# Two mixture-of-experts layers: blocks of 96 rows in units of three in place of blocks of 128 rows in units of four

## What was changed

Blocks hold 96 rows: a first part of 64 (`LOW`) as before and a second part of 32 (`REST`), whose matmuls have 32 stationary columns and 256 streamed columns, four of them side by side in the array. The loop takes three blocks in a turn (`UNIT`), with 54 blocks at most. The number of turns is rounded to the nearest integer from (extra blocks)/3 + 11, so 0 or 1 extra block makes 33 blocks, 2 to 4 make 36. Gate-up weights, down weights, gathered rows, turned rows and results have three buffers each. All three of both kinds of weights are asked for at the start of `route`. In the loop the gate-up weights of block n+1 are asked for ahead of the down weights of block n. The router's tiles are allocated in an order that lets the turned rows be freed before the expert weights are allocated. The scatter writes half rows for the first part and quarter rows for the second.

```diff
-NBLK = PAIRS // P + NE
-QUAD = 4
+LOW, REST = 64, 32
+CAP = LOW + REST
+UNIT = 3
+NBLK = (PAIRS // CAP + NE) // UNIT * UNIT + UNIT
...
 class Routing
-        self.xg = [g.sb(ctx, f"{tag}_xg{u}", [P, D]) for u in range(2)]
+        self.gate4 = g.sb(ctx, f"{tag}_gate4", [P, D // 4])
+        self.xg = [g.sb(ctx, f"{tag}_xg{u}", [P, D]) for u in range(UNIT)]
...
 def route
-            ts(r.full[:, :], pk[64:65, 0:NBLK], 0.5, None, ALU.is_gt)
+            ts(r.full[:, :], pk[LOW:LOW + 1, 0:NBLK], 0.5, None, ALU.is_gt)
...
-                ts(usf[:, i:i + 1], cum[0:1, NE - 1:NE], 1.0 / QUAD, NE / QUAD + 0.375 - i, ALU.mult, ALU.add)
+                ts(usf[:, i:i + 1], cum[0:1, NE - 1:NE], 1.0 / UNIT, (NE + 1) / UNIT - i, ALU.mult, ALU.add)
...
 class ExpertWeights
-        self.gu = [g.sb(ctx, f"{tag}_gu{u}", [P, 2, KD, FF]) for u in range(self.AHEAD)]
-        self.d = [g.sb(ctx, f"{tag}_d{u}", [P, FF // P, D]) for u in range(2)]
+        self.gu = [g.sb(ctx, f"{tag}_gu{u}", [P, 2, KD, FF]) for u in range(UNIT)]
+        self.d = [g.sb(ctx, f"{tag}_d{u}", [P, FF // P, D]) for u in range(UNIT)]
...
     def first_loads(self, sp):
-        self.load_gu(sp, 0, 0)
-        self.load_gu(sp, 1, 1)
-        self.load_d(sp, 0, 0)
-        self.load_gu(sp, 2, 2)
+        for u in range(UNIT):
+            self.load_gu(sp, u, u)
+            self.load_d(sp, u, u)
...
 def experts, the sync engine
-                for u in range(QUAD):
-                    load_gu(m, u, now[u])
-                    if u < QUAD - 1:
-                        load_d(m - 1, u + 1, old[u])
-                    else:
-                        load_d(m, 0, now[0])
+                for u in range(UNIT + 1):
+                    if u < UNIT:
+                        sp.wait_ge(S["gu_a"], m * UNIT + (u - UNIT + 1))
+                        sp.wait_ge(S["gu_b"], m * UNIT + (u - UNIT + 1))
+                        ew.load_gu(sp, u, now[u])
+                    if u:
+                        sp.wait_ge(S["down_a"], m * UNIT + (u - UNIT))
+                        sp.wait_ge(S["down_b"], m * UNIT + (u - UNIT))
+                        ew.load_d(sp, u - 1, now[u - 1])
...
 TensorE: the turned rows
-                        mm = pe.transpose(px[half][:, j * P:(j + 1) * P], xg[b][:, kk:D:KD], g.ident[:, :])
+                        mm = pe.transpose(px[half][:, j * CAP:(j + 1) * CAP], xg[u][0:CAP, kk:D:KD],
+                                          g.ident[0:CAP, 0:CAP])
...
+            def gate_up_rest(u):
+                for kk in range(KD):
+                    for c in range(2):
+                        for h in range(2):
+                            q, f = 2 * c + h, h * FH + c * FQ
+                            mm = pe.matmul(pgu[1][q * REST:(q + 1) * REST, 0:2 * FQ], xT[u][:, kk, LOW:CAP],
+                                           ew.gu[u][:, :, kk, f:f + FQ], start=(kk == 0),
+                                           stop=(kk == KD - 1), skip_group_check=True)
+                return mm
...
+            def down_rest(u):
+                for k in range(KF):
+                    for q in range(4):
+                        mm = pe.matmul(pd[1][q * REST:(q + 1) * REST, 0:DQ], hidT_rest[:, k % 2, k // 2, :],
+                                       ew.d[u][:, k, q * DQ:(q + 1) * DQ], start=(k == 0), stop=(k == KF - 1),
+                                       skip_group_check=True)
+                return mm
```

More of the change, by code:

```diff
@@ L151, in constants @@
         tok_i = g.sb(ctx, "tok_i", [P, NT], I32)
+        last = g.sb(ctx, "last_quarter", [P, 1])
         counted, = g.sems(ctx, "c", "counted")
@@ L2242, in _ @@
                                stop=True, skip_group_check=True)
+            for c in range(4):
+                mm = pe.matmul(pgate4[c * REST:(c + 1) * REST, 0:D // 4], g.ones[:, 0:REST], diag[:, 2 * c:2 * c + 2, :],
+                               start=True, stop=True, skip_group_check=True)
             mm.then_inc(S["gated"], 1)
@@ L2248, in _ @@
             pe.wait_ge(S["paired"], 1)
[L2249 to L2252, removed]
+            for c in range(2):
+                pe.matmul(pl[c * LOW:(c + 1) * LOW, 0:NBLK], g.ident[:, 0:LOW], pairf[:, :], start=True, stop=True,
+                          skip_group_check=True)
+            for c in range(4):
+                mm = pe.matmul(pl[c * REST:(c + 1) * REST, NBLK:2 * NBLK], g.ident[:, LOW:CAP], pairf[:, :], start=True,
+                               stop=True, skip_group_check=True)
             mm.then_inc(S["dealt"], 1)
@@ L2260, in _ @@
             act.activation(ex[:, :], ex[:, :], ACT.Exp).then_inc(S["dexp"], 1)
-            for b in range(2):
+            for b in range(UNIT):
                 act.activation(r.xg[b][:, :], bc(g.ones[:, 0:1], [P, D]), ACT.Copy, scale=0.0).then_inc(S["blanked"], 1)
@@ L2428, in experts, with units_used, unit_last @@
         S = dict(zip(names, g.sems(ctx, tag, *names)))
-        pairs = {n: g.sems(ctx, tag, n + "0", n + "1") for n in "idxd didxd stored".split()}
-        pairs["x_in"] = r.x_in
+        slots = {n: g.sems(ctx, tag, *[f"{n}{u}" for u in range(UNIT)]) for n in "idxd didxd stored".split()}
+        slots["x_in"] = r.x_in
         block = g.stage(ctx)
[L2434 to L2438, removed]
+        def units_used(eng):
+            return eng.value_load(r.used[0:1, 0:1], min_val=-(-NE // UNIT), max_val=UNITS)
+        def unit_last(eng):
+            return eng.value_load(r.used[0:1, 1:2], min_val=-(-NE // UNIT) - 1, max_val=UNITS - 1)
         def reach(eng, sem, value):
@@ L2443, in reach @@
                 eng.wait_ge(sem, value)
[L2445 to L2451, removed]
+        expert = r.expert[:, :].rearrange("a (m u) -> a m u", u=UNIT)
+        full = r.full[:, :].rearrange("a (m u) -> a m u", u=UNIT)
         @block.sync
         def _(sp):
[L2455 to L2469, removed]
-                for u in range(QUAD):
-                    load_gu(m, u, now[u])
-                    if u < QUAD - 1:
-                        load_d(m - 1, u + 1, old[u])
-                    else:
-                        load_d(m, 0, now[0])
[L2476 to L2479, removed]
@@ new lines, in _ @@
+            with sp.Fori(1, units_used(sp)) as m:
+                now = [sp.value_load(expert[0:1, bass.ds(m, 1), u], min_val=0, max_val=NE - 1) for u in range(UNIT)]
+                for u in range(UNIT + 1):
[7 more added lines that the diff above has]
+                        ew.load_d(sp, u - 1, now[u - 1])
@@ L2498, in _ @@
[L2498 to L2499 removed]
+                    .then_inc(slots["x_in"][u], 16)
+            halves = y_dram.rearrange("r (c n) -> (r c) n", c=2)
+            quarters = y_dram.rearrange("r (c n) -> (r c) n", c=4)
+            dest = r.dest[:, :, :].rearrange("p s (m u) -> p m u s", u=UNIT)
             def scatter(m, u, dst):
[L2503 to L2513 removed]
@@ L2515, in _ @@
-            for u in range(2, QUAD):
-                gather(0, u, tk[:, 0:1, u])
-            with pool.Fori(1, quads_used(pool)) as m:
-                for u in range(QUAD):
+                pool.wait_ge(S["ya"], m * UNIT + (u + 1))
+                pool.wait_ge(S["yb"], m * UNIT + (u + 1))
+                reach(pool, slots["stored"][u], m * 32)
+                pool.tensor_copy(didx[u][:, :], dst).then_inc(slots["didxd"][u], 1)
+                pool.wait_ge(slots["didxd"][u], m + 1)
+                pool.sem_inc(S["asked"], 1)
@@ new lines, in scatter @@
+                for s, (rows, parts) in enumerate(((halves, 2), (quarters, 4))):
+                    pool.indirect_dma_start(out=rows, out_offset=bass.IndirectOffsetOnAxis(ap=didx[u][:, s:s + 1], axis=0),
+                                            in_=y[u][s][:, :], in_offset=None, bounds_check=parts * PAIRS - 1,
+                                            oob_is_err=False).then_inc(slots["stored"][u], 16)
+            with pool.Fori(1, units_used(pool)) as m:
+                for u in range(UNIT):
@@ L2519, in _ @@
                     gather(m, u, tk[:, bass.ds(m, 1), u])
                     scatter(m - 1, u, dest[:, bass.ds(m - 1, 1), u, :].rearrange("p a s -> p (a s)"))
-            end = quad_last(pool)
+            end = unit_last(pool)
             gather(end + 1, 0, tk[:, bass.ds(end + 1, 1), 0])
-            for u in range(QUAD):
+            for u in range(UNIT):
                 scatter(end, u, dest[:, bass.ds(end, 1), u, :].rearrange("p a s -> p (a s)"))
@@ L2537, in turn, with gate_up_low @@
                     mm.then_inc(S["xt_b"] if half else S["xt_a"], 1)
-            def gate_up(u, s):
+            def gate_up_low(u):
                 for kk in range(KD):
-                    for half in range(2):
-                        mm = pe.matmul(pgu[s][half * HALF:(half + 1) * HALF, :],
-                                       xT[u % 2][:, kk, s * HALF:(s + 1) * HALF],
-                                       ew.gu[u][:, :, kk, half * FH:(half + 1) * FH], start=(kk == 0),
+                    for h in range(2):
```

(109 more changed lines are left out.)

186 lines of the change are left out of this document (85 added, 101 removed).

## What the kernel has to compute

```python
def routed_experts(xt, expert_id, weights, w_gate, w_up, w_down):
    # xt [1024, 1024]; expert_id, weights [1024, 2]
    # w_gate, w_up [32, 1024, 512]; w_down [32, 512, 1024]
    ...                                   # sort the 2048 pairs by expert, cut into blocks of one expert each
    def expert_block(args):
        xs, e = args
        hid = jax.nn.silu(xs @ w_gate[e]) * (xs @ w_up[e])
        return hid @ w_down[e]
    yb = lax.map(expert_block, (xb, block_expert)).reshape(n_slots, D)
    contrib = yb[slot] * w_sorted[:, None].astype(yb.dtype)
    return jax.ops.segment_sum(contrib, tok_sorted, num_segments=T)
```

## Baseline

| | before |
|---|---|
| median of 3 runs | 3381.0 us (3378.68 to 3386.77) |
| the profiled execution | 3375.32 us, span 3373.6 us |
| granted TensorE clock, mean of the span | 0.952 |
| PE busy | 3079.4 us (91%) |
| layer 0: first expert weight load asked for | 950.4 us |
| layer 1: first expert weight load asked for | 2701.9 us |
| layer 1: blocks computed | 32, of them 10 with the second part |
| layer 0: blocks computed | 32, of them 17 with the second part |
| weights of one block | 4096 KB gate-up, 2048 KB down |
| PE waits for layer 1's down weights | 41.5 us |

### One profiled run, no edit

The page is one execution under the profiler, slowest core; times in us unless marked ns, Lnnn a source line. Parts: engine busy times, 40 slices in busy tenths (PEclk is TensorE's granted clock), DMA queues, the critical chain, the costliest instruction groups (busy, mean ns, idle before and its releaser), DMA issues. The chain is left out here.

```text
span 3373.6 us, 41645 instructions
## 1 busy us (share of the span) xinstructions
PE 3079.4 (91%) x14759; PEld 1627.6 (48%) x14760; DVE 1246.2 (37%) x2998; ACT 887.3 (26%) x1754; POOL 572.8 (17%) x1019
## 2 busy tenths in 40 slices
PE   8969999698969999998899999999999969988886
PEld 6536544485434333443566666666544434333332
DVE  5867754573442122222433332233312231222224
ACT  1034333142221111111345544445501110111111
POOL 0000010461101122121211111111100001122223
PEclk9979999798979999999899999999999979999998
DMA  8910011233179899985411011110041087899975
GB/s 331 353 42 1 1 32 44 64 82 104 56 298 363 337 380 413 400 351 200 170 38 38 4 35 38 38 38 1 0 145 37 32 344 305 354 426 424 412 314 220
DMA packets 182218, 613.06 MB, mean 182 GB/s; under 512 B 55193, under 2 KB 106132, under 8 KB 149046
## 3 DMA queue, kind: packets, MB, share of 16 engines
q1 hardware_dynamic: 150998, 566.46, 43.2%
q0 software_dynamic: 22080, 42.01, 3.2%
q10 hardware_dynamic: 8992, 2.62, 0.3%
HBM read 592.59 MB, written 53.00 MB: 191 GB/s over the span
## 5 line engine op out<-in xcount | busy, mean ns | idle before, releaser
L1969 PE MATMUL ret_pqkv<-ret_w,hT_mix 128*128 128x512 f32 x1024 | 452.4, 595 | 2.2 <-PEq L2709 2.2
L2542 PE MATMUL f0e_pgu<-f0w_gu,f0e_xT 128*64 128x512 f32 x1568 | 345.4, 596 | 8.5 <-issue 4.7
L1831 PE MATMUL mo_py<-mo_w,mixT 128*128 128x512 f32 x768 | 335.1, 597 | 4.7 <-DMA mo_w<-in_hy_w_out_dram 2.5
L2542 PE MATMUL f1e_pgu<-f1w_gu,f1e_xT 128*64 128x512 f32 x1344 | 296.8, 597 | 7.5 <-issue 3.8
L1969 PEld LDWEIGHTS ret_pqkv<-ret_w,hT_mix 128*128 128x128 f32 x1024 | 190.5, 191 | 218.2 <-issue 218.2
L1831 PEld LDWEIGHTS mo_py<-mo_w,mixT 128*128 128x128 f32 x768 | 146.0, 192 | 186.6 <-issue 178.7
L2542 PEld LDWEIGHTS f0e_pgu<-f0w_gu,f0e_xT 128*64 128x64 f32 x1568 | 124.5, 138 | 224.0 <-issue 224.0
L1977 PE MATMUL ret_pgate<-ret_w,hT_mix 128*128 128x256 f32 x1024 | 231.6, 379 | 0.0
L2561 PE MATMUL f1e_pd<-f1w_d,f1e_hidT 128*64 128x512 f32 x672 | 167.1, 648 | 43.4 <-DMA f1w_d<-in_moe_w_down_dram 41.5
L1977 PEld LDWEIGHTS ret_pgate<-ret_w,hT_mix 128*128 128x128 f32 x1024 | 189.6, 190 | 23.6 <-issue 0.5
L2542 PEld LDWEIGHTS f1e_pgu<-f1w_gu,f1e_xT 128*64 128x64 f32 x1344 | 103.6, 138 | 195.3 <-issue 195.2
(11 more groups left out here) (565 smaller groups left out, 4485.3 us busy)
## 6 DMA issues: line engine op xcount, KB each, us to landing
f0w_gu<-in_moe_w_gate_dram SPq DMA_DIRECT2D x32, 2048.0 KB, 10.9
f0w_gu<-in_moe_w_up_dram SPq DMA_DIRECT2D x32, 2048.0 KB, 16.5
f0w_d<-in_moe_w_down_dram SPq DMA_DIRECT2D x64, 1024.0 KB, 13.1
f1w_gu<-in_moe_w_gate_dram SPq DMA_DIRECT2D x32, 2048.0 KB, 15.4
f1w_gu<-in_moe_w_up_dram SPq DMA_DIRECT2D x32, 2048.0 KB, 25.7
f1w_d<-in_moe_w_down_dram SPq DMA_DIRECT2D x64, 1024.0 KB, 14.2
mixT<-in_ada_w_dram SPq DMA_DIRECT2D x80, 512.0 KB, 5.7
ret_w<-in_ret_w_in_dram SPq DMA_DIRECT2D x16, 1024.0 KB, 10.0
```

The lines of the kernel that those rows point to most:

```text
L1831: mm = pe.matmul(py[t % 3][:, half * 512:(half + 1) * 512], mixT[:, kk, t * P:(t + 1) * P], ws[:, kk, half * 512:(half + 1) * 512], start= ...
L1969: mm = pe.matmul(p_qkv[s % 2][:, :], g.hT[:, kk, t * P:(t + 1) * P], w[h % 2][:, kk, 0:512], start=(kk == 0), stop=(kk == KD - 1))
L2542: mm = pe.matmul(pgu[s][half * HALF:(half + 1) * HALF, :], xT[u % 2][:, kk, s * HALF:(s + 1) * HALF], ew.gu[u][:, :, kk, half * FH:(half + ...
```

## On the chip

The edit saved 1.0% of the run time.

The changed kernel takes 3346.77 us (3342.8 to 3350.07, 4 runs) where the kernel before takes 3381.63 us. The ratio is 0.9895, 95% interval 0.9878 to 0.9912: faster by 35 us, where 83 us were forecast.

What follows compares the result with a forecast made beforehand. TensorE and memory were taken as close limits, with memory capping the gain. Gains of 45 us in layer 0 and 50 in layer 1, less routing, gave about -90 us, 3291 us; partly held back to 3298 us, range 3262 to 3355.

Steps and rivals of the forecast that it cites:

- The second part takes half the time: Experts' second part: four 256-column matmuls side by side, one every 53 ns, taking 90 us off TensorE in layer 0, 53 in layer 1.
- 33 blocks in both layers, and no more: Block count of the experts: 33 thought likeliest in both layers, with 17 and 10 experts above 64 rows, none above 128.
- the largest risk of the forecast: Experts over 96 rows: 36 blocks in both layers give about 3388 us, 39 each about 3478 us; slower side given 0.08.
- Memory runs at 0.42 MB/us from the first load on, so 224 MB take 530 us: Each layer's loads: 33 blocks of 6.29 MB plus 16.8 MB of rows, ending at about 1480 and 3232 us.
- Work alone would give 78 us in layer 0: TensorE in the experts: 90 us saved less about 12 us for a 33rd block gives 78 us; layer 1 gives 41.
- Before, the end of layer 0 is at 1551 us: End of layer 0 before the change, about 1551 us, set against about 1495 us after; gain counted as 45 us.
- the 7 us held back: Whole kernel: allowance for imperfect overlap, moving the forecast from 3291 us to 3298 us.
- The third down buffer removes most of the 41.5 us wait in layer 1: Layer 1 experts: a third down buffer should remove most of TensorE's 41.5 us wait for down weights.
- The 33rd block costs about 12 us: Experts of each layer: one block more adds about 12 us of TensorE work.
- Routing grows by two or three microseconds a layer: Routing of each layer: two or three microseconds more for the third blank and the second gate row.

## Afterwards

### Why the prediction was wrong

The main cause of the small gain: where most blocks need no second part, memory set the pace already before the change, and the change moves more bytes, not fewer. The kernel got faster by 35 us (ratio 0.9895), where 83 us were forecast: layer 1, from its first gate-up to its last down matmul, by 7.5 us in place of 50, layer 0 by 24.8 us in place of 45. From the ninth block of layer 1 on the DMA engines were busy 1.00 of the time before and after, and 24 blocks in 380.3 us became 25 blocks in 399.9 us. With the second part of a block put back from 32 rows to 64 the kernel took 3404.7 us (ratio 1.0077), so that part is worth some 60 us, and everything else in the change (the 33rd blocks, the buffers, the order of the loads, the units of three) costs 26 us on balance. The part takes 135 us off TensorE, so less than half of that came back as time.

- *The second part takes half the time.* Right, and almost to the size: 3.66 and 1.94 us for 7.05 and 3.58 us, so 5.0 us a part where 5.3 were forecast. The records of gate-up came one every 57 ns, where 53 were asked for. The Trainium skill, "TensorE: Matmul & The Clock Gate", section "Part 3: Packing small matmuls — row/col tiling", says that matmuls on separate column groups run at the same time; the trace agrees, with 64 records of 256 columns in 3.66 us where 32 records of 512 columns took 7.05.
- *33 blocks in both layers, and no more.* Right, and in layer 1 with some luck. It was the largest risk of the forecast, and one expert there has four rows over 96, which are all that the 33rd block holds (0.02 MB scattered behind it, 0.00 MB in layer 0); a second such expert would have made 36 blocks.
- *Memory runs at 0.42 MB/us from the first load on, so 224 MB take 530 us.* This is the step that failed. The bytes were right (592 us at a mean of 379 GB/s is 224 MB in layer 0), the rate was not. 0.42 is what memory does in the best slices. It needs a buffer free at any time, and that is so only where TensorE is the faster of the two. In the first eight blocks of layer 1, all with a second part, it moved 330 GB/s over 151 us; at 0.42 MB/us the same bytes take 119. In the last 48 us, with the loads ending, it moved 229. The layer took 594 us from its first load where 543 were forecast. In layer 0 the loads ran at 354 GB/s for the first 111 us, at 410 to 414 in the middle, and the work behind the landing of the last loads took about 28 us, where 15 were allowed. A layer is not the larger of two totals, but the sum over its stretches of what is larger there. Two runs show both floors of layer 1: 490 us with an eighth of the down weights, 524 us with no second part computed (memory then moved 413 GB/s from the first block on), against 550 us in the changed kernel. In layer 0 the same cut of the down weights took 17 us off.
- *Work alone would give 78 us in layer 0.* At the measured 5.0 us a part, less 12 us for the 33rd block, it would be some 72 us, and 24.8 arrived. With fewer bytes to load (the same cut of the down weights) layer 0 took 533 us, still only 42 us less than before the change. So memory explains 17 us of what is missing there, and some 30 us are TensorE's own: in that run it stood still for 17.7 us at the turns of the loop, and matmuls behind them ran at a lower clock.
- *Before, the end of layer 0 is at 1551 us.* Mis-read: the last gate-up matmul starts at 1547.4 us, but two down products of two parts each follow, and their last matmul starts at 1565.0. Read rightly, the row makes the forecast gain of layer 0 some 14 us larger, so this slip brought the forecast nearer to the measured time by luck, as did the 7 us held back.
- *The third down buffer removes most of the 41.5 us wait in layer 1.* Wrong: the wait is 53.5 us and now stands at the gate-up weights, and with the second part put back to 64 rows it stood there too, at 48.1 us. From the ninth block on the DMA engines were busy 1.00 of the time at 420 GB/s before the change, and 1.00 at 415 after it, so there were no faster loads to be had. The prediction also passed over that the gate-up weights lose their fourth buffer; what that costs by itself no run shows. The Trainium skill, "DMA: Bandwidth & Descriptors", section "Specifications", gives 435 GB/s as the ceiling of the fabric; the trace agrees, as no slice of 84 us in these profiles goes above 426.
- *The 33rd block costs about 12 us.* Right in size: without it, each layer took 12 us less, 25 us in all (ratio 0.9822 to the kernel before). Whether these are TensorE's work, as the prediction has them, or the block's bytes is open.
- *Routing grows by two or three microseconds a layer.* Not seen: from the first weight load to the first gate-up matmul it took 39.7 us in both layers before, 38.4 and 40.1 us after.
- *Not foreseen: the turn of the loop.* TensorE's queue reads flags there. Behind the short matmuls of a second part TensorE stood still for 2.5 to 3.0 us, and in most cases the granted clock was lower for the matmuls that follow (0.60 over 3.5 us in the case looked at). The first eight blocks of layer 1, where TensorE sets the pace, gave 27 us, though their smaller parts alone take off nearly 40. With the reads spread over the turn the kernel took 9 us less by the ratios (0.9867, 0.9851 to 0.9884, against 0.9895, 0.9878 to 0.9912), the waits at the turn fell by 8.9 us in layer 0, and the wait for weights rose by 8.9 us.
- *The order of the loads* had no term of its own in the sum. With the down weights asked for first the kernel was 9 us slower by the medians and 12 us by the ratios (0.9931, 0.9907 to 0.9955, against 0.9895), so by these the new order is worth a quarter to a third of the gain; the intervals just overlap.

### What to carry to other kernels

Cut a stage into stretches of like blocks before you price a change, and take for each stretch the larger of compute time and bytes at the rate that memory reaches; the sum of these is the forecast, and it lies above both totals (550 us for layer 1 here, over floors of 490 and 524). Where the share of the DMA engines already stands at 1.00, faster matmuls return nothing, and a block more costs time. Before you change the size of a block or the unit of a loop, price the blocks that this adds: here one in each layer, empty in layer 0 and with four rows in layer 1, cost 25 us, where the smaller parts brought 60.

### What the runs showed of the hardware

How long TensorE stands still at the turn of a loop goes with how long the matmuls ahead of it last. Behind a down part of 32 records of 256 columns (1.93 us) PE stood still for 2.50 us; behind one of 16 records of 512 columns, the first part of the block (3.65 us), for 0.51 us. Over all turns of the changed kernel whose wait has no releaser it was 2.49 to 2.95 us in the eight cases of the first kind, and 0.20 to 0.61 us in the four of the second. With the flags read one at a time the waits of layer 0 fell from 14.1 to 5.2 us, so the reads are what TensorE waits for. In each of the two cases the last part and the wait add up to 4.2 to 4.4 us, as if the four reads and the branch took that long from the start of the last part on; this is not shown. The Trainium skill, "Advanced Engine Details and Errata", section "Engine Queue Depths", gives 64 entries for TensorE, with the note that tiling complicates it. By that page, as an estimate, the whole small part, whose 16 matmuls and their weight loads show as 64 records, fits into the queue; no run here counted the entries.

After 2.4 us of standing still, the granted clock was 0.60 of full speed over the next 3.5 us, and the next part of gate-up took 8.78 us in place of 7.09; after 0.51 us it took 7.09. So here an idle time of 2.5 us cost about 4.2 us. It does not always: of the eight turns with such a wait seven were followed by a part of 8.59 to 8.78 us, and one, after 2.49 us at 1240.8 us in layer 0, by a part of 7.09 us. Why that one was spared is not known.
